# Final RMS norm of a two-block transformer: weights in PSUM, norms and one store cut in halves, one operation for a variance of two halves

### What does this kernel compute?

```python
def first_block(x, ...):
    ...
    y = jnp.einsum('bsd,de->bse', merged, w_out[l])
    x = x + rms_norm(y, g_post[l], NORM_EPS)
    return x

def second_block(x, ...):
    ...
    h = rms_norm_2(x, norm_mlp[l])
    x = x + jnp.square(jax.nn.relu(h @ w_up[l])) @ w_down[l]
    return rms_norm_2(x, norm_final)

def rms_norm_2(x, g):
    y = x * lax.rsqrt(jnp.mean(x * x, axis=-1, keepdims=True) + EPS)
    return y * g
```

### What does the change do?

- `square_sum` of the final norm and `out_tile` of the post norm scale by D ** -0.5 inside the square, so the sums of squares come out divided by D.
- `variance` of two halves becomes one operation, (sum 0 + EPS) + sum 1, in place of an add and a dependent multiply-add.
- ScalarE copies the 1024 weights from SBUF to two banks of `lin` in PSUM, behind the square of the first half of tile 3. The final norms read them there.
- The second norm (tile 3) is made in two halves, with the variance of tile 0 and `last_tile(1)` between them. The last norm (tile 1) is made in two halves, and each is stored with its own transfer of 256 KB, the first issued by SyncE, the second by ScalarE.

```diff
--- before.py
+++ after.py
@@ -542,6 +542,7 @@
         s_made = sem("s_made")
         m1_copied = sem("m1_copied")
         down_read = sem("down_read")
+        gain_copied = sem("gain_copied")
         partial_added = sem("partial_added")
         final_ready = sem("final_ready")
         out_done = sem("out_done")
@@ -682,6 +683,8 @@
             g0 = G["mlp"][0]
             return {"z": sc[:, tile, :], "q": tr[:, tile, :], "r": lin[:, (g0 + tile) % 4, :],
                     "v": lin[:, (g0 + 2 + tile) % 4, :]}[name]
+
+        gain_banks = lin[:, 1:3, :]
 
         block = ctx.enter_context(nc.Block())
 
@@ -771,9 +774,10 @@
             for n, t in enumerate(FINAL_ORDER):
                 if n == 2:
                     continue
+                cols = slice(0, T) if n == 3 else slice(0, D)
                 sp.wait_ge(final_ready, n + 1)
-                sp.dma_start(x_out[:, t, :], B["x_res"][:, t, :]).then_inc(out_done, 16)
-            sp.wait_ge(out_done, 16 * NT)
+                sp.dma_start(x_out[:, t, cols], B["x_res"][:, t, cols]).then_inc(out_done, 16)
+            sp.wait_ge(out_done, 16 * (NT + 1))
 
             sp.wait_ge(x1_parked, 16 * NT)
             sp.wait_ge(beta_out, 32)
@@ -1594,11 +1598,12 @@
                 return a[name][0:1, :].partition_broadcast(P) if len(a[name].shape) == 2 else \
                     a[name].rearrange("(o d) -> o d", o=1).partition_broadcast(P)
 
-            def square_sum(q, n, x, junk, half=0):
+            def square_sum(q, n, x, junk, half=0, scale=1.0):
 
                 if q > 0:
                     act.wait_ge(sq_done, q)
-                act.activation(junk, x, ACT.Square, accum_out=sumsq[:, n, half:half + 1]).then_inc(sq_done, 1)
+                act.activation(junk, x, ACT.Square, scale=scale, accum_out=sumsq[:, n, half:half + 1])\
+                    .then_inc(sq_done, 1)
 
             def turned_hi(r, out):
                 act.wait_ge(tr_done, r + 1)
@@ -1903,7 +1908,7 @@
                 g = G["out1"][4 * j + t]
                 step(g)
                 act.wait_ge(act_evac, AN[g] - 1)
-                act.activation(B["junk_y"][:, :], bank(g), ACT.Square,
+                act.activation(B["junk_y"][:, :], bank(g), ACT.Square, scale=D ** -0.5,
                                accum_out=sumsq[:, N0["post"] + t, j:j + 1]).then_inc(act_evac, 1)
 
             def x1_square(t):
@@ -2216,7 +2221,8 @@
             def final_square(tile, half):
                 x = B["x_res"][:, tile, T * half:T * half + T]
                 squares[0] += 1
-                square_sum(Q0["final"] + squares[0] - 1, N0["final"] + FINAL_ORDER.index(tile), x, B["junk3"][:, :], half)
+                square_sum(Q0["final"] + squares[0] - 1, N0["final"] + FINAL_ORDER.index(tile), x, B["junk3"][:, :], half,
+                           D ** -0.5)
 
             act.wait_ge(lin_step, ST[G["mlp"][8 * FF_CHUNKS - 1]])
             load(B["gain3"][:, :], row("norm_final_2"), gain_in[5])
@@ -2225,9 +2231,17 @@
                                      (1, 1, 16)):
                 act.wait_ge(down_read, last + read)
                 final_square(tile, half)
+                if read == 10:
+
+                    act.wait_ge(gain_in[5], 16)
+                    act.activation(gain_banks, B["gain3"][:, :].rearrange("p (a b) -> p a b", a=2), ACT.Copy)\
+                        .then_inc(gain_copied, 1)
             act.wait_ge(final_ready, 3)
             t = FINAL_ORDER[2]
             act.dma_start(x_out[:, t, :], B["x_res"][:, t, :]).then_inc(out_done, 16)
+            act.wait_ge(final_ready, 5)
+            t = FINAL_ORDER[3]
+            act.dma_start(x_out[:, t, T:2 * T], B["x_res"][:, t, T:2 * T]).then_inc(out_done, 16)
 
         @block.vector
         def _(dve):
@@ -2269,8 +2283,11 @@
 
                 src = sumsq[:, n, 0:1]
                 if halves == 2:
-                    link(dve.tensor_tensor(src, src, sumsq[:, n, 1:2], ALU.add))
-                dve.tensor_scalar(var[:, n:n + 1], src, 1.0 / D, EPS, ALU.mult, ALU.add).then_inc(done, 1)
+
+                    dve.scalar_tensor_tensor(var[:, n:n + 1], src, EPS, sumsq[:, n, 1:2], ALU.add, ALU.add)\
+                        .then_inc(done, 1)
+                else:
+                    dve.tensor_scalar(var[:, n:n + 1], src, 1.0 / D, EPS, ALU.mult, ALU.add).then_inc(done, 1)
 
             def normed(name, t, out, x, gain, places=2):
 
@@ -3084,27 +3101,33 @@
                         add_partial(it, 1, 0, "u3", ALU.subtract, 7)
                     if last and k in (8, 10):
                         late_partials(it, k // 10, True)
-            def final_norm(n):
-                r, x = N0["final"] + n, B["x_res"][:, FINAL_ORDER[n], :]
-                dve.wait_ge(rstd_done, r + 1)
-                dve.scalar_tensor_tensor(x, x, rstd[:, r:r + 1], B["gain3"][:, :], ALU.mult, ALU.mult)\
-                    .then_inc(final_ready, 1)
+            def final_norm(n, halves=(0, 1), done=True):
+
+                dve.wait_ge(rstd_done, N0["final"] + n + 1)
+                r, c = N0["final"] + n, slice(T * halves[0], T * halves[-1] + T)
+                x = B["x_res"][:, FINAL_ORDER[n], c]
+                gain = gain_banks.rearrange("p a b -> p (a b)")[:, c]
+                ins = dve.scalar_tensor_tensor(x, x, rstd[:, r:r + 1], gain, ALU.mult, ALU.mult)
+                if done:
+                    ins.then_inc(final_ready, 1)
 
             def final_variance(n):
                 dve.wait_ge(sq_done, Q0["final"] + 5 + n)
                 variance(N0["final"] + n, halves=2)
 
-            dve.wait_ge(gain_in[5], 16)
             for n in range(2):
                 final_variance(n)
             last_tile(0)
+            dve.wait_ge(gain_copied, 1)
             final_norm(0)
+            final_norm(1, (0,), done=False)
             final_variance(2)
             last_tile(1)
-            final_norm(1)
+            final_norm(1, (1,))
             final_variance(3)
             final_norm(2)
-            final_norm(3)
+            for half in range(2):
+                final_norm(3, (half,))
 
 
 INPUTS = ["x", "g_pre", "w_in", "b_forget", "lambda_q1", "lambda_k1", "lambda_q2", "lambda_k2", "g_subln",
```

### What does the profiler show before the change?

How to read it: one execution, slowest core, us unless ns; L and a number is a source line. 1 busy time by engine, 2 the same in 40 slices (tenths; PEclk the granted TensorE clock), 3 DMA queues, 4 the chain that set the end, 5 groups by cost and what they waited for, 6 DMA issues and landing times.

```text
span 1207.1 us, 16138 instructions
## 1 busy us (share of the span) xinstructions
PE 1188.6 (98%) x6066; PEld 988.7 (82%) x6066; DVE 736.5 (61%) x1122; ACT 618.8 (51%) x1043; POOL 151.4 (13%) x233
## 2 busy tenths in 40 slices
PE   9999999999999999999999999999999999999997
PEld 7787888678888888888788898888898888888885
DVE  6666567755333465774277675355647658559478
ACT  5556685675232345532566454353456355354463
POOL 3033123410000020000033100010001010000011
PEclk9999999999999999999999999999999999999998
DMA  6422234113432434342112445221386463753732
GB/s 196 107 51 54 69 93 119 36 54 105 105 104 91 170 101 147 96 132 70 52 54 105 155 123 159 88 88 53 89 244 140 145 152 88 216 115 87 209 70 88
DMA packets 151740, 133.35 MB, mean 110 GB/s; under 512 B 5298, under 2 KB 124146, under 8 KB 151667
## 3 DMA queue, kind: packets, MB, share of 16 engines
q1 hardware_dynamic: 144688, 113.39, 31.3%
q0 software_dynamic: 3456, 12.58, 5.5%
q10 hardware_dynamic: 3522, 6.39, 1.5%
HBM read 115.55 MB, written 4.22 MB: 99 GB/s over the span
## 4 chain that ended last, share of the span: by engine, by line
PE 91%; DVE 5%; ACT 2%; issue 1%; POOL 0%; POOLq 0%; ACTq 0%; DVEq 0%
PE lin L941 23%; PE lin L943 23%; PE lin L942 23%; PE tr L1122 2%; PE sc L943 2%; PE sc L942 2%; PE sc L941 2%; PE sc L1132 1%; PE tr L941 1%; PE tr L942 1%; PE tr L943 1%; PE tr L1115 1%; PE sc L1134 1%; PE lin L1158 1%; DVE neg_max L2321 1%
## 5 line engine op out<-in xcount | busy, mean ns | idle before, releaser
L941 PE MATMUL lin<-h_hi,w_hi 128*128 128x512 f32 (+1 forms) x824 | 318.0, 386 | 0.4 <-DVE v_hl L2377 0.4
L943 PE MATMUL lin<-h_hi,w_lo 128*128 128x512 f32 (+1 forms) x824 | 310.0, 376 | 0.0
L942 PE MATMUL lin<-h_lo,w_hi 128*128 128x512 f32 (+1 forms) x824 | 309.7, 376 | 0.0
L2296 DVE TENSOR_TENSOR w_lo<-w_raw,w_hi 128x1024 fp32r<-128x1024 f32 x160 | 195.8, 1227 | 154.7 <-ACT w_hi L1583 153.6
L1583 ACT ACTIVATE w_hi<-w_raw 128x1024 fp32r<-128x1024 f32 x162 | 170.7, 1055 | 142.8 <-PE lin L943 51.6
L943 PEld LDWEIGHTS lin<-h_hi,w_lo 128*128 128x128 f32 x824 | 155.5, 189 | 28.7
L941 PEld LDWEIGHTS lin<-h_hi,w_hi 128*128 128x128 f32 x824 | 155.7, 189 | 28.0 <-issue 0.6
L942 PEld LDWEIGHTS lin<-h_lo,w_hi 128*128 128x128 f32 x824 | 155.9, 189 | 25.0 <-issue 0.2
L2321 DVE TENSOR_REDUCE neg_max<-sc 128x1 f32<-128x128 f32 (+3 forms) x112 | 52.5, 479 | 72.2 <-PE sc L1134 52.0
L2296 DVE TENSOR_TENSOR u_lo<-u_raw,u_hi 128x256 fp32r<-128x256 f32 (+2 forms) x48 | 37.3, 778 | 71.2 <-ACT u_hi L2192 38.6
L1625 ACT ACTIVATE p<-sc,neg_max 128x128 f32<-128x128 f32 (+1 forms) x80 | 42.2, 527 | 69.2 <-DVE neg_max L2321 69.0
(11 more groups left out here) (378 smaller groups left out, 2343.3 us busy)
## 6 DMA issues: line engine op xcount, KB each, us to landing
w_raw<-in_w_in SPq DMA_DIRECT2D x74, 512.0 KB, 3.9
w_raw<-in_w_up SPq DMA_DIRECT2D x32, 512.0 KB, 4.3
wd_b<-in_w_down SPq DMA_DIRECT2D x24, 512.0 KB, 5.3
w_raw<-in_w_out SPq DMA_DIRECT2D x16, 512.0 KB, 3.5
w_raw<-in_w_xkv SPq DMA_DIRECT2D x16, 512.0 KB, 3.9
x_m<-in_x SPq DMA_DIRECT2D x8, 512.0 KB, 6.1
w_raw<-in_w_branch SPq DMA_DIRECT2D x8, 512.0 KB, 3.9
w_raw<-in_w_xq SPq DMA_DIRECT2D x8, 512.0 KB, 4.0
```

What stands on the lines that cost most here:

```text
L941: pe.matmul(o, lh, rh, start=start, stop=False)
L942: pe.matmul(o, lh, rl, start=False, stop=False)
L943: return pe.matmul(o, ll, rh, start=False, stop=stop)
L2296: return dve.tensor_tensor(out, x, as_f32(hi), ALU.subtract)
```

### How long did it take before?

| what | before |
|---|---|
| time, median of 3 (lowest to highest) | 1209.05 us (1208.83 to 1209.42) |
| the profiled execution's own time | 1208.98 us |
| its span in the profile | 1207.1 us |
| TensorE busy | 1188.6 us, 98% |
| VectorE busy | 736.5 us, 61% |
| ScalarE busy | 618.8 us, 51% |
| GpSimd busy | 151.4 us, 13% |
| mean granted TensorE clock | 0.996 |

### What was expected?

TensorE was taken to feed the end up to `last_tile(1)`, with VectorE's norms and the queued stores behind it. The end's 0.9 us plus the post norm's 0.15 made about 1.05 us, giving 1208.0 us, between 1207.1 and 1208.9.

### What happened to the run time?

The edit hardly moved the run time (-0.16%).

| what | before | after |
|---|---|---|
| time, median of 14 executions each (lowest to highest) | 1208.84 us (1207.24 to 1209.42) | 1206.11 us (1205.72 to 1208.50) |
| ratio, 95% interval | | 0.9984 (0.9976 to 0.9991) |
| the profiled execution's own time | 1208.98 us | 1205.81 us |
| its span | 1207.1 us | 1203.9 us |
| mean granted TensorE clock in it | 0.996 | 0.998 |

The changed kernel is faster by 0.16% by the ratio, and by 2.7 us by the medians, where 1.05 us was forecast. The 14 executions of either kernel do not lie around one value. Before: six between 1207.24 and 1207.54, eight between 1208.83 and 1209.42. After: nine between 1205.72 and 1206.27, five between 1207.45 and 1208.50. The two traces differ by 3.2 us of span, and they happen to come one from the upper group of before and one from the lower group of after. So the difference is taken apart along the trace, first.

A forecast was written before the change was run, and what follows sets the result against it.

The forecast's parts named there:

- The level: Whole kernel: 1208.0 us after the change, between 1207.1 and 1208.9; chance 0.93 for within 0.2%.
- the sum's 1.05 us: Whole kernel: 0.9 us at the end plus 0.15 at the post norm, a gain of 0.09%.
- The last addition: `last_tile(1)`: start at 1198.96 us unchanged; 0.22 us of slack and two shorter variances pay for the half norm, about 0.64.
- The end: Final norms and stores: tile 0's norm starts near 1200.6 instead of 1201.02; norms and stores end 0.85 to 0.9 us earlier.
- The weights in PSUM: Final norms: GpSimd's power takes about 0.55 us instead of 1.52, and 0.44 us of VectorE's wait goes.
- the stores queue up: Final stores: the two halves queue behind tile 0, 0.64 us each, to 1205.3; halving pays little, since the wires are full.
- The post norm: Post norm: TensorE waits 0.7 us for VectorE's norm; four shorter variances may take 0.1 to 0.3 of that.

### Why the forecast of 1208.0 us was wrong in its level and about right in its difference

**The level failed.** The prediction took 1.05 us off a time before of 1209.05 us, the median of three executions, as if the kernel had one level of time, and gave 1207.1 us as its lower bound. The measured median is 1206.11 us. That starting level is the step that failed: the unchanged kernel has a second level of time, 1.8 us lower, in about half of its executions, and the sum had no term for it. This is the main cause of the gap. Behind the two levels stands the clock: TensorE's granted clock falls to 1.2 GHz for about 3.4 us, near 470 us, in some executions and not in others (this is called the dip here), which by the traces costs 1.5 to 1.7 us of the 1.8; what makes up the rest is open. All three executions of the time before had been of the upper group. Over 70 executions of the kernel before, 33 lay around 1207.31 us and 37 around 1209.15 us; the sum's 1.05 us taken off 1207.31 us would have given 1206.26 us. After the change nine of 14 lay around 1205.81 us and five around 1207.74 us, so the median moved from one group to the other: 2.7 us by the medians, 1.2 to 1.5 us from group to group in the comparison of 14 with 14 (1207.34 to 1205.81, 1208.95 to 1207.74). The change itself is 1.3 us of the 2.7 us; the rest is which group a median fell into. The shorter post norm doesn't remove the dip: with it alone the profiled execution had it. Whether the changed end makes it rarer is not shown. With the end as before, 47 of 81 executions were in the upper group, with the changed end 9 of 25, which chance can give; the three traces with the dip all have the old end, and the two uncut ones without it the changed end. No execution of the upper group after was profiled; its mean clock, 0.997 to 0.998 where the others show 0.998 to 0.999, fits the dip and doesn't prove it.

**The difference was close.** With the matmuls of 16 and 32 rows just ahead of the dip cut down to 8 columns in both kernels, each fell into one group, 1206.06 us before and 1204.76 us after: 1.30 us, where the sum said 1.05. The two ran on different chips, on which the unchanged kernel differed by 0.2 us.

**The last addition isn't delayed, as forecast.** The prediction held that a half norm fits ahead of it because two variances become shorter. It starts 0.42 us behind the last matmul's start before and 0.43 us after.

**The end: 0.9 us forecast, 0.86 measured.** From the last matmul's start to the end the program took 8.56 us before and 7.70 us after. The norm of tile 0 ends 0.49 us earlier on that count (3.75 and 3.26 us): of the norm of tile 3, 1.28 us long, one half now runs ahead of the last addition, and the variance in between is one operation. The stores behind it move as one stretch of 2.9 us, where before the last store came 0.25 to 0.5 us behind the drained third one. No run splits the 0.49 us between the half norm and the variance.

**The weights in PSUM: right on GpSimd, wrong as a term of the gain.** The prediction counted the 0.44 us for which VectorE waited for GpSimd's power among what the change takes away. The power did drop from 1.52 to 0.55 us and the wait did go. But with the weights back in SBUF (and the same matmuls cut down) the power took 1.52 us, VectorE waited 0.44 us, and the kernel took 1204.59 us against 1204.76: nothing. The prediction's own remark that the stores queue up decided it: the end came 4.4 us behind the norm of tile 0 in both, though the last tile was ready 0.55 us later in one. Its first half was still there before tile 0 had drained; a last tile stored in one piece was not tried. By the Trainium skill, "SBUF — State Buffer", section "SBUF: two separate sides", VectorE and GpSimd share one pair of ports that an instruction holds to its end, and a VectorE operation with two SBUF inputs takes it against a GpSimd operation that reads SBUF. The traces agree: 1.52 us beside a norm with two SBUF inputs, 0.55 us beside one that reads its weights from PSUM.

**The post norm was mis-sized.** The prediction gave it 0.1 to 0.3 us of TensorE's 0.7 us of wait. By the starts of the matmuls it gave about 0.56 us: from the first transposes of the launch to the gate's first product are 458.87 to 459.00 us in the four traces with the short variance and 459.46 to 459.51 us in the four with the long one. In the view of waits one of the two went (0.28) and the other fell from 0.40 to 0.22. Each removed dependent add lay in VectorE's chain to the transposes, about 0.19 us each, and what the chain gained came back whole.

### What carries over to other kernels?

Look at single executions, not at the median of three, before a forecast of 1 us: if they fall into groups, find the stretch of the trace that parts them, and compare group with group or take the cause away in both kernels. Where the stores at the end queue up, the end is set by when the second to last tile is ready, and having the last tile ready earlier is worth nothing (here 0.55 us of it) as long as its first piece is there before the tile ahead has drained. A pair of dependent operations of one column on VectorE costs about 0.2 us more than one operation, and where another engine waits for the chain, that came back whole here.

### What did the runs show of the hardware?

TensorE's clock can fall behind matmuls that keep it busy without a gap. Ahead of the dip stand 2.6 us of float32 matmuls 16 and 32 rows deep; TensorE is busy for all of it, and then it runs at 1.2 GHz for about 3.4 us in some executions. Made 8 columns wide, they take 0.75 us; none of the 24 executions of the three kernels so cut was in an upper group, and none of their three traces has the dip. Whether it is their few rows, their slow pace or the length of the stretch that counts was not told apart. The Trainium skill, "TensorE: Matmul & The Clock Gate", section "What's actually happening", says that this gate lets through one of these two levels, and that the same kernel counts a different number of slow matmuls at its start from run to run. The trace's 0.50 and 1.00 agree with the levels; here what comes and goes from run to run is a dip in the middle.
